# A two-layer streaming encoder on one core: squares between head units, weight sums between the first down additions, token sums first

## The chip, the core and the metric

The kernel runs on one core of a Trainium2 chip. The core has a matrix engine (TensorE, PE in the profile), a vector engine (VectorE, DVE), a scalar engine (ScalarE, ACT), GpSimd (POOL) and a queue engine for transfers (SyncE, SP). The metric is the device time of one execution in microseconds, the median of several runs. An outcome within 0.3% counts as no change.

## The reference, cut to what matters

Two layers over 576 tokens (512 of a prompt, 64 of a sample) of 1024 channels, with DFF = 2816. Each layer has two gated FFNs, a mixer and a cross attention between them, each followed by a layer norm:

```python
def layer_norm(x, g, b):
    mu = jnp.mean(xf, -1, keepdims=True)
    var = jnp.mean(jnp.square(xf - mu), -1, keepdims=True)
    return (xf - mu) * lax.rsqrt(var + LN_EPS) * g + b
def swiglu(x, w_gate, w_up, w_down):
    return (jax.nn.silu(x @ w_gate) * (x @ w_up)) @ w_down
...
    x = layer_norm(ALPHA * x + 0.5 * swiglu(x, ffn1_gate, ffn1_up, ffn1_down), g[0], b[0])
    mix, state = parallel_mixer(x, ...)
    x = layer_norm(ALPHA * x + mix, g[1], b[1])
    x = layer_norm(ALPHA * x + cross_attention(x, mem_k, mem_v, x_wq, x_wo), g[2], b[2])
    x = layer_norm(ALPHA * x + 0.5 * swiglu(x, ffn2_gate, ffn2_up, ffn2_down), g[3], b[3])
```

## The kernel before, in words

Channels lie on the 128 partitions, tokens on the free axis, in two halves of 288. To keep float32 accuracy every operand of a product is split in a high part (rounded to the matrix engine's format) and a low part (what is left); a product is three passes, high x high, high x low, low x high. The weights come as a stream of units of 128 x 1024 float32 (512 KB) through a ring of three raw buffers, `w_raw`. SP loads unit u+3 when unit u has been split (`unit_split`). POOL splits most units in `unit`: one TENSOR_SCALAR for the high part, four TENSOR_TENSOR of 128x256 for the low part, some 3.9 us; it first waits for room in the unit's home (`unit_done`, told by PE).

An FFN has 22 tiles of hidden channels. Tiles 0 to 2 are its *head*: six units (gate and up), one half of the tokens after the other, written to six PSUM banks (four of pairD, one of pairA, one of pairB for each half). ACT makes the silu of a gate bank (`silu_half`), DVE the hidden half (`hidden_half`: product with the up bank, then the low part, for which ACT's high part, `hi_half`, must be there). Tiles 3 to 20 come as *tile pairs* of gate and up: seven block products by Strassen's scheme in Winograd's form, on sums of blocks. For these DVE makes four sums of tokens once for an FFN (`tokens_made`; T1 to T4, high parts by ACT in `tokens_hi`, low parts in `tokens_lo`) and four sums of weight blocks for each tile pair (`sums`; S1 to S4, high parts by ACT in `sums_hi`, low parts by DVE in `sums_lo`); POOL makes the low parts of the three plain blocks (`pair_lo`). PE's `tile_pair` runs the products, DVE puts them together (`combine`, `hidden`). Between two pairs PE does a `down` product of eight tiles in the two double banks D0 and D1, and DVE adds each to `y` (`down_add`). `half_body(k)` is pair 3+2k, a down product, and pair 4+2k; it runs for k = 0 by itself, then in loops. Tile 21 and the last down rows are the `tail`.

A norm needs the sums of `y` and of its squares: ACT squares (`square`), POOL adds the squares (`squares_sum`, seven additions for each half of the tokens, each after ACT's next square), and PE averages both over the partitions (`stats`, L735). The statistics of the first half stand in PE's tail, those of the second half in the head of what comes next. The order on every engine is the order of the code; each engine waits for the others' semaphores only. `fi` is the FFN in a layer, `l` the layer: the first to fourth FFN are (l, fi) = (0, 0), (0, 1), (1, 0), (1, 1).

Of the lines that the change and the prediction touch: L735 is `stats`, L487 `down`, L496 the half projections of head and tail, L666 `tile_pair`; L1761 and L1769 `hidden_half` and its low part, L1779 to L1784 `tokens_made`, L1790 `tokens_lo`, L1802 to L1808 `sums`, L1816 `sums_lo`, L1868 the first down additions, L1987 the low part of a normed half; L2450 and L2457 `unit`, L2474 `pair_lo`, L2517 `squares_sum`.

## Time and profile before

| what | value |
|---|---|
| median of 3 runs | 2661.3 us (2660.62 to 2668.99) |
| the profiled execution's own time | 2672.16 us |
| its span, first to last instruction | 2670.3 us |
| PE matmuls, busy | 2463.7 us (92%) |
| DVE, busy | 1707.9 us (64%) |
| ACT, busy | 924.1 us (35%) |
| POOL, busy | 1413.9 us (53%) |
| chain that ended last | PE 71%, DVE 12%, POOL 7%, issue 6%, ACT 3% |
| transfers | 204.10 MB, 76 GB/s over the span |

Busy time is that in which an instruction of the engine was running; the chain is followed back from the last instruction to what released each one.

### The profile page before, as it was taken

How to read it: one execution, taken by the hardware profiler on the slowest of the kernel's cores; microseconds unless marked ns; L12 is line 12 of the kernel's file. 1: busy time of each engine (PE TensorE's matmuls, PEld its weight loads, DVE VectorE, ACT ScalarE, POOL GpSimd, SP SyncE). 2: the span in 40 equal slices, each digit the busy share in tenths (PEclk: the TensorE clock that was granted, in tenths of full speed). 3: DMA queues.
4: the chain of work that ended last, by engine and by line, in shares of the span. 5: the costliest groups of instructions: out<-in, count | busy, mean ns of one | idle time of the engine just before them, and what ended most of it. 6: DMA issues, size and time to landing. Idle time of an engine off the chain costs nothing.

```text
span 2670.3 us, 49634 instructions
## 1 busy us (share of the span) xinstructions
PE 2463.7 (92%) x17586; PEld 2343.7 (88%) x17586; DVE 1707.9 (64%) x2569; ACT 924.1 (35%) x1760; POOL 1413.9 (53%) x1589
## 2 busy tenths in 40 slices
PE   7999997999988889999799999979999888899998
PEld 7999996988767789999799999969887777899997
DVE  5677754653647667777367777546545476677775
ACT  3333324322325533333143333243223156233334
POOL 4466574633238445566725566736332383555564
PEclk9999998988989999999899999989889799999999
DMA  4222221212112112222202222312121121222221
GB/s 177 79 95 94 94 95 54 72 49 71 60 48 72 42 63 80 94 94 102 88 29 83 83 94 94 102 47 79 49 67 57 48 80 34 72 88 86 87 102 52
DMA packets 61114, 204.10 MB, mean 76 GB/s; under 512 B 6808, under 2 KB 13976, under 8 KB 60312
## 3 DMA queue, kind: packets, MB, share of 16 engines
q1 hardware_dynamic: 52288, 184.83, 20.3%
q10 hardware_dynamic: 8664, 17.17, 1.8%
q8 instruction: 94, 1.54, 0.2%
q14 instruction: 68, 0.56, 0.1%
HBM read 195.66 MB, written 7.88 MB: 76 GB/s over the span
## 4 chain that ended last, share of the span: by engine, by line
PE 71%; DVE 12%; POOL 7%; issue 6%; ACT 3%; ACTq 0%; DMA 0%; DVEq 0%; POOLq 0%; SPq 0%
PE pairD L487 19%; PE pairB L666 17%; PE pairA L666 13%; PE pairA L487 5%; PE pairD L496 4%; POOL w L2457 3%; PE pairB L487 2%; POOL scratch L2517 2%; PE pairB L496 1%; PE pairD L800 1%; PE pairD L802 1%; POOL t L2457 1%; PE pairA L496 1%; POOL w L2450 1%; DVE prx L2412 1%
## 5 line engine op out<-in xcount | busy, mean ns | idle before, releaser
L2474 POOL TENSOR_TENSOR w<-w_raw,w 128x256 fp32r<-128x256 f32 x360 | 311.2, 890 | 334.5 <-DVE w_0f L1808 307.6
L2457 POOL TENSOR_TENSOR w<-w_raw,w 128x256 fp32r<-128x256 f32 x556 | 471.0, 877 | 11.6
L2450 POOL TENSOR_SCALAR w<-w_raw 128x1024 fp32r<-128x1024 f32 x139 | 147.8, 1063 | 384.6 <-issue 380.2
L487 PE MATMUL pairD<-h_hi,w 128*128 128x288 f32 x1536 | 289.5, 306 | 35.6 <-DVE y L1868 19.5
L487 PEld LDWEIGHTS pairD<-h_hi,w 128*128 128x128 f32 x1536 | 240.0, 198 | 39.8 <-DVE y L1868 20.5
L666 PE MATMUL pairB<-tq,w 128*128 128x288 f32 x1728 | 247.4, 295 | 0.0
L1874 DVE TENSOR_TENSOR y<-y,pairD 128x576 f32<-128x576 f32 x256 | 192.1, 750 | 78.6 <-PE pairD L487 76.9
L666 PEld LDWEIGHTS pairB<-tq,w 128*128 128x128 f32 x1728 | 235.9, 188 | 0.0
L2474 POOL TENSOR_TENSOR e<-w_raw,e 128x256 fp32r<-128x256 f32 x72 | 66.3, 942 | 268.8 <-ACT e L1225 268.8
L487 PE MATMUL pairD<-h_hi,d 128*128 128x288 f32 x1152 | 206.1, 295 | 1.2 <-DVE y L1874 1.2
L496 PE MATMUL pairD<-x_hi,w 128*128 128x288 f32 x832 | 175.1, 302 | 22.4 <-DVE w L1717 12.3
L666 PE MATMUL pairA<-x_hi,w 128*128 128x288 f32 x864 | 188.1, 294 | 0.0
L1834 DVE TENSOR_TENSOR scratch<-scratch,pairB 128x288 f32<-128x288 f32 x216 | 97.9, 453 | 129.8 <-PE pairB L666 129.3
L487 PEld LDWEIGHTS pairD<-h_hi,d 128*128 128x128 f32 x1152 | 171.1, 188 | 2.2 <-DVE y L1874 2.1
L487 PE MATMUL pairD<-h_lo,w 128*128 128x288 f32 x768 | 170.1, 304 | 0.0
L2517 POOL TENSOR_TENSOR scratch<-scratch 128x288 f32<-128x288 f32 x112 | 98.0, 875 | 120.5 <-ACT scratch L1315 114.4
L1816 DVE TENSOR_TENSOR w<-w_0f,w 128x512 fp32r<-128x512 f32 x180 | 160.2, 890 | 0.0
L496 PEld LDWEIGHTS pairD<-x_hi,w 128*128 128x128 f32 x832 | 137.5, 192 | 25.6 <-issue 20.1
L2457 POOL TENSOR_TENSOR d<-w_raw,d 128x256 fp32r<-128x256 f32 x160 | 156.5, 1008 | 3.3
L487 PE MATMUL pairA<-x_hi,w 128*128 128x288 f32 x832 | 156.2, 306 | 0.0
L666 PEld LDWEIGHTS pairA<-x_hi,w 128*128 128x128 f32 x864 | 143.9, 188 | 0.0
L1238 ACT ACTIVATE scratch<-pairA 128x288 f32<-128x288 f32 x72 | 29.0, 403 | 305.8 <-PE pairA L666 305.8
(415 smaller groups left out, 6437.6 us busy)
## 6 DMA issues: line engine op xcount, KB each, us to landing
w_raw<-in_stream SPq DMA_DIRECT2D x348, 512.0 KB, 3.5
out_ak<-pa ACTq DMA_DIRECT2D x2, 1152.0 KB, 4.1
out_y<-y SPq DMA_DIRECT2D x8, 288.0 KB, 2.2
mem_raw<-in_mem ACTq DMA_DIRECT2D x2, 1024.0 KB, 4.8
cst<-in_consts ACTq DMA_DIRECT2D x1, 1740.0 KB, 9.4
tb_dram<-in_rel ACTq DMA_DIRECT2D x2, 768.0 KB
y<-in_x ACTq DMA_DIRECT2D x2, 576.0 KB, 7.1
y<-in_x ACTq DMA_DIRECT2D x1, 1152.0 KB, 11.2
```

What stands on the lines that cost most here:

```text
L487: ins.append(mm(out[0:m, half, 0:n], wt, mv_[:, c:c + n], start=(start and i == 0), stop=(stop and i == 2)))
L496: return [mm(out[:, 0:HT], wt, mv_[:, c], start=(start and i == 0), stop=(stop and i == 2)) for i, (wt, mv_) in enumerate(((wh, hi), (wh, ...
L666: ins.append(mm(bank.t[:, 0:HT], wt[:, k], mv_[:, k], start=(start and k == i_ == 0), stop=(k == 3 and i_ == 2), skip_group_check=not start))
L800: i = mm(o[m, cols], lhs, dT[:, h, tok], start=True, stop=(t == 0))
L1238: f(sil[1][:, 0:HT], A.bank[0].t[:, 0:HT], ACT.Copy).then_inc(m1_kept.sem, 1)
L1816: v.tensor_tensor(lo, raw, hi.bitcast(F32), ALU.subtract).then_inc(sum_lo.sem, 1)
L1834: v.tensor_tensor(out, a, b, op).then_inc(combined.sem, 1)
L1874: v.tensor_tensor(both(y[:, n]), both(y[:, n]), pair.halves(), ALU.add)\
L2450: pool.tensor_scalar(hi, w_raw[:, j], 1.0, 0.0, ALU.mult, ALU.add).then_inc(unit_hi, 1)
L2457: i_ = pool.tensor_tensor(lo[:, b], w_raw[:, j, b], hi[:, b].bitcast(F32), ALU.subtract)
L2474: i_ = pool.tensor_tensor(lo[:, c], src[:, c], hi[:, c].bitcast(F32), ALU.subtract)
L2517: pool.tensor_tensor(s2[:, c], a[:, c], sil[n % 2][:, c], ALU.add)\
```

## The change

It does five things.

1. After each FFN that units follow, POOL's two `squares_sum` calls no longer stand behind six head units, but behind the second and the fifth.
2. In `half_body(0)` DVE's sums of weights for pair 4 and their low parts stand between the eight down additions, and no longer ahead of them.
3. `tokens_made` stands ahead of an FFN's first `hidden_half` on DVE, in the order T1, T2, T3, T4; `tokens_hi` on ACT behind two silu halves.
4. `tokens_lo` is POOL's and no longer DVE's, ahead of `pair_lo` of pair 3.
5. For pair 3, sums and high parts are put in between the hidden halves in smaller lots (those that need no room earlier), and PE waits for each bank and for tokens by their number where a product needs them, and not for all four banks ahead of the pair.

```diff
+TOKENS = (T1, T2, T3, T4)
+HI_ORDER = (A11, A12, A22, *SUMS)
+HI_FIRST = (A11, S1, S3, S2, A12, A22, S4)
...
 tile_pair (PE)
+                    def emptied(bank):
+                        pe.wait_ge(bank.free.sem, bank.free.value(l, bank.n))
+                    def token_sums(n):
+                        pe.wait_ge(tx_ready.sem, tx_ready.value(l, 4 * fi + n))
+                    if first:
+                        emptied(A.bank[0])
+                    else:
                         pe.wait_ge(gate_on.sem, at(gate_on, 2, -1))
                     tell_over(part(A.bank[0], A11, x_[0][0], True))
                     if first:
-                        pe.wait_ge(tx_ready.sem, tx_ready.value(l, 4 * fi + 4))
+                        emptied(A.bank[1])
+                        token_sums(2)
...
                 def ffn(fi, u0, x_stage, h0, before, j):
                     head(u0, x_stage, [(x, fi, f) for f in range(3) for x in "gu"], before)
-                    banks_read(A, B)
                     tile_pair(u0 + 6, 3, fi)
...
 ffn (ACT)
+                    silu_half(fi, 0, 0)
+                    silu_half(fi, 1, 0)
+                    tokens_hi(fi)
+                    hi_half(fi, 0, 0)
+                    hi_half(fi, 1, 0)
+                    silu_half(fi, 2, 0)
+                    hi_half(fi, 2, 0)
+                    raw_hi(fi, 3, 0, (A11,))
+                    sums_hi(fi, 3, (0, 1, 2))
+                    silu_half(fi, 0, 1)
+                    hi_half(fi, 0, 1)
+                    raw_hi(fi, 3, 0, (A12, A22))
+                    sums_hi(fi, 3, (3,))
+                    for t in range(1, 3):
+                        silu_half(fi, t, 1)
+                        hi_half(fi, t, 1)
...
 ffn (DVE)
-                    for h in range(2):
-                        for t in range(3):
-                            if (h, t) == (0, 2):
-                                tokens_made(fi)
-                            hidden_half(fi, t, h)
-                            if (h, t) == (0, 2):
-                                tokens_lo(fi)
-                            if (h, t) == (1, 0):
-                                sums(fi, 3, 0)
-                                sums(fi, 3, 2)
-                            if (h, t) == (1, 1):
-                                for n in range(4):
-                                    sums_lo(fi, 3, n)
+                    tokens_made(fi)
+                    for t in range(3):
+                        hidden_half(fi, t, 0)
+                    sums(fi, 3, (0, 1, 2))
+                    hidden_half(fi, 0, 1)
+                    sums(fi, 3, (3,))
+                    for n in range(3):
+                        sums_lo(fi, 3, n)
+                    hidden_half(fi, 1, 1)
+                    sums_lo(fi, 3, 3)
+                    hidden_half(fi, 2, 1)
...
 half_body (DVE)
-                        if k == 0:
-                            hidden_lo(fi, t, h0, off)
-                            sums(fi, r, 0)
-                            sums(fi, r, 2)
-                        for n in range(KT):
-                            down_add(k, n, off)
-                            if n == 1 and k:
-                                hidden_lo(fi, t, h0, off)
-                            if n in (1, 2, 4, 5):
-                                sums_lo(fi, r, (1, 2, 4, 5).index(n), off)
+                        if k:
+                            for n in range(KT):
+                                down_add(k, n, off)
+                                if n == 1:
+                                    hidden_lo(fi, t, h0, off)
+                                if n in (1, 2, 4, 5):
+                                    sums_lo(fi, r, (1, 2, 4, 5).index(n), off)
+                        else:
+                            for n in range(KT):
+                                down_add(k, n, off)
+                                if n == 0:
+                                    hidden_lo(fi, t, h0)
+                                elif n < 5:
+                                    sums(fi, r, (n - 1,))
+                                else:
+                                    sums_lo(fi, r, n - 5)
...
 POOL
+                def tokens_lo(fi):
+                    for n, t in enumerate(TOKENS):
+                        hi, lo = tx[t]
+                        pool.wait_ge(tx_hi.sem, tx_hi.value(l, 4 * fi + n + 1))
+                        pool.wait_ge(tx_made.sem, tx_made.value(l, 4 * fi + (2, 4, 3, 4)[n]))
+                        pool.tensor_tensor(lo, tx_f[t], hi.bitcast(F32), ALU.subtract).then_inc(tx_ready.sem, 1)
+
                 def ffn_units(at):
                     fi = at // FFN2_AT
+                    tokens_lo(fi)
...
                 ffn_units(0)
-                units(mix, mix + HEAD)
+                units(mix, mix + 2)
                 squares_sum(0, 0)
+                units(mix + 2, mix + 5)
                 squares_sum(0, 1)
+                units(mix + 5, mix + HEAD)
...
-                if l + 1 < DEPTH:
-                    units(UNITS, UNITS + HEAD)
+                last = l + 1 == DEPTH
+                units(UNITS, UNITS + (0 if last else 2))
                 squares_sum(3, 0)
+                units(UNITS + 2, UNITS + (2 if last else 5))
                 squares_sum(3, 1)
+                units(UNITS + 5, UNITS + (5 if last else HEAD))
```

POOL behind the first FFN, before: t is the home of a tail unit, w of a head unit, `scratch` holds squares and their sums.

```order
L2457 TENSOR_TENSOR t<-w_raw,t 128x256 x4
L2450 TENSOR_SCALAR w<-w_raw 128x1024
...
L2450 TENSOR_SCALAR w<-w_raw 128x1024
L2457 TENSOR_TENSOR w<-w_raw,w 128x256 x4
L2517 TENSOR_TENSOR scratch<-scratch 128x288 x14
L2450 TENSOR_SCALAR w<-w_raw 128x1024
```

And now, at the same place:

```order
L2481 TENSOR_SCALAR w<-w_raw 128x1024
L2488 TENSOR_TENSOR w<-w_raw,w 128x256 x4
L2556 TENSOR_TENSOR scratch<-scratch 128x288 x7
L2481 TENSOR_SCALAR w<-w_raw 128x1024
...
L2488 TENSOR_TENSOR w<-w_raw,w 128x256 x4
L2556 TENSOR_TENSOR scratch<-scratch 128x288 x7
L2481 TENSOR_SCALAR w<-w_raw 128x1024
```

The fourteen additions are parted in two groups of seven, with two units ahead of the first, three between them and one behind.

DVE behind the last combination of pair 3, before (REGISTER_ALU and ISA rows are waits; `w_0f` are weight sums, `y<-y,pairD` down additions):

```order
L1847 TENSOR_TENSOR h_lo<-scratch,h_hi 128x576
L412 REGISTER_ALU
L416 REGISTER_ALU
L1802 TENSOR_TENSOR w_0f<-w_raw 128x512
L1803 TENSOR_TENSOR w_0f<-w_raw 128x512
L1805 REGISTER_ALU
L1806 TENSOR_TENSOR w_0f<-w_0f,w_raw 128x512
L1807 REGISTER_ALU
L1808 TENSOR_TENSOR w_0f<-w_0f,w_raw 128x512
L1135 ISA
L1868 SCALAR_TENSOR_TENSOR y<-y,pairD 128x576 x2
```

And now:

```order
L1866 SCALAR_TENSOR_TENSOR scratch<-scratch 128x576
L1157 ISA
L1891 SCALAR_TENSOR_TENSOR y<-y,pairD 128x576
L1871 REGISTER_ALU
L1872 TENSOR_TENSOR h_lo<-scratch,h_hi 128x576
L1891 SCALAR_TENSOR_TENSOR y<-y,pairD 128x576
L419 REGISTER_ALU
L423 REGISTER_ALU
L1833 TENSOR_TENSOR w_0f<-w_raw 128x512
L1157 REGISTER_ALU
L1891 SCALAR_TENSOR_TENSOR y<-y,pairD 128x576
```

The first down addition has moved ahead of the low hidden part and of all four sums, and each later addition stands behind one sum.

DVE at an FFN's start, before (`tq_f` are token sums, `h_lo` the low part of a hidden half):

```order
L1761 SCALAR_TENSOR_TENSOR scratch<-scratch,pairD 128x288
L1768 ISA
L1769 TENSOR_TENSOR h_lo<-scratch,h_hi 128x288
L1761 SCALAR_TENSOR_TENSOR scratch<-scratch,pairD 128x288
L1768 REGISTER_ALU
L1769 TENSOR_TENSOR h_lo<-scratch,h_hi 128x288
L1779 TENSOR_TENSOR tq_f<-y 128x1152
L1780 TENSOR_TENSOR tq_f<-y 128x1152
L1781 ISA
L1782 TENSOR_TENSOR tq_f<-y,tq_f 128x1152
```

And now:

```order
L1808 TENSOR_TENSOR tq_f<-y 128x1152
L1809 ISA
L1810 TENSOR_TENSOR tq_f<-y,tq_f 128x1152
L1811 TENSOR_TENSOR tq_f<-y 128x1152
L1812 REGISTER_ALU
L1813 TENSOR_TENSOR tq_f<-y,tq_f 128x1152
L1157 ISA
L1162 REGISTER_ALU
L1790 SCALAR_TENSOR_TENSOR scratch<-scratch,pairD 128x288
```

The four token sums have moved ahead of the first hidden half, which frees the first bank; their four low parts (128x1152 each) are gone from DVE and stand on POOL ahead of pair 3's plain blocks.

## Rows read from the trace of the kernel before

**Rows 1.** Waits of PE, whole span: total us, times, longest us.

```profile
PE pairA L735 <- POOL scratch L2517: 57.5, 11, 18.0
PE pairD L487 <- DVE y L1868: 19.5, 4, 4.9
...
PE pairA L666 <- DVE scratch L1761: 16.9, 4, 7.1
```

**Rows 2.** Timeline of POOL after FFN one: start, us, instruction [idle before].

```profile
395.48 1.04 POOL L2450 TENSOR_SCALAR w<-w_raw 128x1024 fp32r<-128x1024 f32 x1
...
404.09 1.26 POOL L2450 TENSOR_SCALAR w<-w_raw 128x1024 fp32r<-128x1024 f32 x1
...
420.09 0.79 POOL L2517 TENSOR_TENSOR scratch<-scratch 128x288 f32<-128x288 f32 x1
421.43 5.46 POOL L2517 TENSOR_TENSOR scratch<-scratch 128x288 f32<-128x288 f32 x6 [0.55 <-ACT scratch L1315]
439.87 0.81 POOL L2517 TENSOR_TENSOR scratch<-scratch 128x288 f32<-128x288 f32 x1 [12.98 <-ACT scratch L1315]
...
474.66 1.05 POOL L2450 TENSOR_SCALAR w<-w_raw 128x1024 fp32r<-128x1024 f32 x1 [23.88 <-issue]
```

**Rows 3.** Timeline of PE at the same place.

```profile
427.02 1.32 PE L735 MATMUL pairA<-scratch,cst 128*128 128x288 f32 x2 [17.95 <-POOL scratch L2517]
...
432.89 0.30 PE L496 MATMUL pairD<-h_hi,t 128*128 128x288 f32 x1
...
464.63 0.29 PE L496 MATMUL pairB<-x_hi,w 128*128 128x288 f32 x1
```

**Rows 4.** Timeline of PE in the last FFN's tail, behind which no units follow.

```profile
2636.50 0.65 PE L735 MATMUL pairA<-scratch,cst 128*128 128x288 f32 x2
...
2640.63 0.29 PE L496 MATMUL pairD<-h_hi,t 128*128 128x288 f32 x1
```

**Rows 5.** Timeline of DVE at the start of FFN two.

```profile
929.29 0.76 DVE L1987 TENSOR_TENSOR x_lo<-y,x_hi 128x576 fp32r<-128x576 f32 x1 [1.08 <-ACT x_hi L1337]
...
934.09 1.36 DVE L1779 TENSOR_TENSOR tq_f<-y 128x1152 f32<-128x1152 f32 x1 [0.20 <-DVE h_lo L1769]
...
938.02 1.36 DVE L1784 TENSOR_TENSOR tq_f<-y,tq_f 128x1152 f32<-128x1152 f32 x1
...
941.44 5.17 DVE L1790 TENSOR_TENSOR tq<-tq_f,tq 128x1152 fp32r<-128x1152 f32 x4
```

**Rows 6.** Timeline of PE in FFN two: second half's head, pair 3, down product.

```profile
934.76 0.29 PE L496 MATMUL pairD<-x_hi,w 128*128 128x288 f32 x1
...
958.58 0.60 PE L666 MATMUL pairA<-x_hi,e 128*128 128x288 f32 x1 [4.47 <-DVE scratch L1761]
...
980.00 0.85 PE L487 MATMUL pairD<-h_hi,w 128*128 128x288 f32 x2 [4.89 <-DVE y L1868]
```

**Rows 7.** Timeline of DVE at that down product.

```profile
974.66 1.23 DVE L1802 TENSOR_TENSOR w_0f<-w_raw 128x512 f32<-128x512 f32 x1
...
979.21 1.41 DVE L1868 SCALAR_TENSOR_TENSOR y<-y,pairD 128x576 f32<-128x576 f32 x2
```

**Rows 8.** Stretches: length, busy (instructions) of PE, PEld, DVE, ACT, POOL, granted clock, DMA.

```profile
980.00:983.40 3.40, 3.40 (x14) 3.40 (x15) 1.32 (x3) 0.00 (x0) 0.56 (x1) 0.50 0.43 139
983.40:991.00 7.60, 7.60 (x59) 7.60 (x58) 5.88 (x8) 1.68 (x3) 3.99 (x5) 1.00 0.19 76
```

**Rows 9.** DVE beside POOL and alone; POOL by groups, 414 to 427 us.

```profile
19.35 1.76 DVE L1717 TENSOR_TENSOR w<-w_raw,w 128x1024 fp32r<-128x1024 f32 x1
22.51 1.23 DVE L1717 TENSOR_TENSOR w<-w_raw,w 128x1024 fp32r<-128x1024 f32 x1 [1.40 <-POOL w L2457]
...
955.48 0.69 DVE L1816 TENSOR_TENSOR e<-e_0f,e 128x512 fp32r<-128x512 f32 x1
...
L2457 POOL TENSOR_TENSOR w<-w_raw,w 128x256 fp32r<-128x256 f32 x8 | 5.5, 722 | 0.2
```

**Rows 10.** Transfers issued, whole span: times, size, us to landing.

```profile
w_raw<-in_stream SPq DMA_DIRECT2D x348, 512.0 KB, 3.5
```

More of the change, by code:

```diff
@@ L671, in tile_pair @@
                     unit_there(u + 1, BODY * off)
-                    if not first:
+                    def emptied(bank):
[5 more added lines that the diff above has]
+                    else:
                         pe.wait_ge(gate_on.sem, at(gate_on, 2, -1))
@@ L680, in tile_pair @@
                     part(A.bank[1], S2, tx[T2], True)
-                    if not first:
+                    if first:
+                        emptied(B.bank[0])
+                    else:
                         pe.wait_ge(combined.sem, at(combined, 5, -1))
                     part(B.bank[0], S1, tx[T1], True)
-                    if not first:
+                    if first:
+                        emptied(B.bank[1])
+                        token_sums(3)
+                    else:
                         pe.wait_ge(combined.sem, at(combined, 5, 0))
@@ L1285, in half_body @@
                             raw_hi(fi, r)
[L1286 to L1287 removed]
+                            sums_hi(fi, r, range(4))
                         if more:
@@ L1797, in sums @@
                     raw = sums_f[(t - 3) % 2]
[L1798 to L1808 removed]
+                    for n in which:
+                        if n == 0:
+                            raw_there(dve, l, u, off)
+                            raw_there(dve, l, u + 1, off)
+                            if t > 3:
+                                room(dve, l, u, off)
+                        if n == 3 and t == 3:
+                            room(dve, l, u, off)
+                        if n >= 2:
+                            dve.wait_ge(sum_made.sem, at(sum_made, 4, (1, 3)[n - 2]))
+                        out, a, b = ((raw[S1], up[:, 0:4], up[:, 4:8]), (raw[S3], g[:, 0:4], up[:, 0:4]),
+                                     (raw[S2], raw[S1], g[:, 0:4]), (raw[S4], raw[S2], g[:, 4:8]))[n]
+                        v.tensor_tensor(out, a, b, ALU.add).then_inc(sum_made.sem, 1)
                 def sums_lo(fi, t, n, off=0):
```

88 lines of the change are left out of this document (35 added, 53 removed).

## The prediction

> **What bounds the kernel.** I read the waits of TensorE first [rows 1]. TensorE (PE) is busy 92% of the span, so only time in which it stands still, or runs at its lower clock, can be won. Three of its waits belong to places that the change touches: the statistics of a norm (L735) wait 57.5 us for GpSimd (POOL), the first down product (L487) 19.5 us for VectorE (DVE), and the first product of tile pair 3 (L666) 16.9 us for DVE. That is 93.9 us. Then I read the timeline around one place of each kind, and last the granted clock there.
>
> *Norm after an FFN.* At the end of the first FFN PE reached the statistics at 409.07 (427.02 less the 17.95 that it waited) [rows 3]. What it waited for is the last of seven additions of squares on POOL. These began only at 420.09, since POOL first split six head units, begun at 395.48 [rows 2]. Three of the 11 waits in the row are of this size (18.0 at most; 3 x 18 = 54 of 57.5). After the last FFN no units follow, and PE went into the same two statistics without a wait [rows 4].
>
> *First down product.* DVE did four weight sums from 974.66 to 979.21, and only then the first additions of the down product [rows 7]. PE stood for 4.89 until the first of these freed a bank [rows 6]; 19.5 over four FFNs.
>
> *Tile pair 3.* PE stood 4.47 before it [rows 6], for the last hidden half, which in DVE's order stands behind four sums and their low parts; 7.1 in the first FFN [rows 1], and 5.3 in the other two together (16.9 less both).
>
> *Clock.* After these waits the granted clock is 0.50: 14 matmuls in 3.40 us, against 59 in 7.60 at 1.00 [rows 8]. So 0.24 us a matmul instead of 0.13, 14 x 0.11 = 1.5 us for such a stretch, taken as the same in the other FFNs, which goes with the wait if the wait becomes short. During the 18 us wait too the clock fell, and from 427.02 to the end of the next projection took 5.87 [rows 3], after the last FFN 4.13 [rows 4]: 1.7 us more.
>
> **The change, part by part.**
>
> *A. Squares between head units.* No addition is added or removed. Before the first seven stand now two units and not six. The third unit began at 404.09 [rows 2], so the additions begin there and, at the pace of before (420.09 to 426.89, 6.8 us), end at 410.9; statistics at 411.05, a wait of 2.0 instead of 17.95: 16.0 us. The inputs are there: ScalarE (ACT) waits only for POOL. With 1.7 us of clock that is 17.7. What is late next: three units (11.7 us at the 3.9 of a unit) now stand between the two groups, until 422.6. The second group's first addition was at 439.87 [rows 2] and comes 17 us earlier, at 422.9: just in time, and that group has gaps in it. The sixth unit follows at some 434 to 438; PE took it at 464.63 [rows 3], now 447.6, so 9 us to spare. The next unit waited 23.88 us for room anyway [rows 2]. Queued behind POOL's wait for squares are these units and the loads of the three raw buffers behind them; their slack is the same 9 us. A price: POOL's splits now run beside DVE's norm chain, which had POOL idle. I take 1 us each. (17.7 - 1.0) x 3 = 50; the bounds are 45 (no clock back, 1 us each lost) and 53.
>
> *C. Sums between the first down additions.* After the change the first addition stands directly behind the hidden product, so PE's third piece of the down product is not held. DVE then needs for each of the next pieces an addition (0.7 [rows 7]) and a sum (0.69 alone [rows 9], 1.2 while POOL splits [rows 7]): 1.9 us at most, PE 12 x 0.13 = 1.6. Over four pieces DVE falls behind by at most 4 x 0.3, of which two banks of head start cover most; I count 0.4 of waits. The fourth sum now ends some 3.5 us later than before, thus POOL's last piece of pair 4 too, and the load of the next pair behind it; pair 4's second combination then meets PE within 1 us. I count 0.8 for it. Gain for each FFN 4.9 + 1.5 of clock - 1.2 = 5.2, in four 21. Bounds: 10 (half of the wait comes back, no clock) and 27.
>
> *B. Tokens first, low parts by POOL, waits by bank.* The four low parts leave DVE: 5.2 us in the row [rows 5]; the four token sums that stay have the same size and take 5.3, from 934.09 to 939.38. On POOL no row has this size. From below: 256 columns take 0.722 [rows 9], 288 take 0.79 [rows 2], 0.0021 us a column, so 1152 take 2.6; by the whole ratio 4.5 x 0.72 = 3.2. I take 2.6, 10.4 in all. They hide beside PE's head (6 units x 24 x 0.13 = 19 us for each half of the tokens), but they hold POOL until about 945 in the second FFN, pair 3's low parts after them until 955, when PE ended its head at 954.1 (958.58 less 4.47 [rows 6]).
>
> They also meet DVE. A DVE subtraction with two inputs in SBUF took 1.76 beside POOL's splits and 1.23 alone [rows 9]: 0.53 more, not twice as long. So DVE seems to wait for one POOL instruction of 0.72 to end, and with instructions of 2.6 it would wait up to 2.6. The Trainium skill, page "SBUF — State Buffer", section on SBUF's two sides, says the same: a DVE operation with two SBUF inputs and a GpSimd one that reads SBUF exclude each other for a whole instruction, they do not share. By that rule this part of the change is worth less than by an even sharing, and the trace agrees with it. Shared evenly at the row's ratio of 1.43, the waits below would be 1 us shorter in two FFNs, and B 12 instead of 10.
>
> In the second FFN DVE is free for the tokens at 930.05 [rows 5]. It does the first three until 934.0, waits 2.3 to 2.6 for POOL's first low part, and ends the fourth at 937.8; only then comes the first hidden half, at 938.2. PE wants its bank at 934.76 [rows 6]: a new wait of 3.4 us. Each of the three low hidden halves then waits for one POOL instruction, so DVE ends its sums near 955, the last hidden half near 958. PE ends its head at 957.5 and starts pair 3 there, 1.1 us earlier than 958.58. The fourth FFN is the same; in the third PE's head begins late enough (its wait there was 0.8) and all of 0.8 is won. In the first, the tokens are there from the start, and the same chain, begun earlier, ends 1.6 us behind PE's head: 5.5 of the 7.1 are won, and 1 of clock. Sum 6.5 + 2 x 1.1 + 0.8 = 9.5, say 10; bounds 0 and 20 (all of the 16.9, with clock).
>
> **Sum.** 50 + 21 + 10 = 81 us. The profiled execution's own time is 2672.2 for a span of 2670.3, 10.9 above the median of the runs, 2661.3, which is chance of an execution and not of this sum. So 2672.2 becomes 2591, and the median 2661.3 - 81 = 2580.
>
> **Rivals.**
>
> *1. POOL's long instructions cost what they bring.* At 3.2 us each, all of them meeting a DVE instruction, PE's new wait is 4.1 in two FFNs, and pair 3 starts no earlier than now; the first FFN wins 1.7. B is then about 2, and with the clock fallen in the new waits about -1. For it: the 1.76. Against: only low parts made while DVE works count. Time 2661.3 - 50 - 21 + 1 = 2591.
>
> *2. The norm's stall only moves.* POOL's three units between the groups are slowed by DVE and end 4 to 6 us late, and the second statistics wait that long. For it: a POOL subtraction has to let DVE's pass as well, 0.5 us each time, and twelve of them stand there, 6 us. Against: the gaps in the second group, and DVE's norm operations that read PSUM, which were not slowed. 3 x 5 = 15: 2595.
>
> *3. All gives way.* No new waits and the clock stays up: A 53, C 27, B 20, thus 2561.
>
> *4. Slower.* The units behind POOL's second wait come late: POOL waits in the second group for squares that ACT and DVE make, and the sixth unit and all loads stand behind it. Up to 9 us late costs nothing; each us beyond costs 3. To eat 81 us it must be 9 + 27 = 36 us late; at 40, 2672. Only if that group waited for something that itself needs the unit; the order of the code shows no such ring of waits.
>
> *5. Nothing comes of it,* because another limit lies just behind. The loads do not: 348 of 3.5 us are 1218 us of 2670 [rows 10]. In the steady pairs of tiles PE has no wait of size, so what is won ahead of them stays won. 2661.
>
> **Chances.** My forecast 0.60, with a range of its own of 2571 to 2588; rival 1 0.17; 2 0.10; 3 0.09; 4 and 5 0.02 each. The range of 2563 to 2600 leaves out a part of 3 and of 2, and 4 and 5. Within 0.3% (8 us, about what a measurement of this kernel can tell from no change) 0.02, faster 0.96, slower 0.02. The likeliest is 2580.
>
> **What the new profile would show.** A: PE's wait of the statistics for POOL falls from 57.5 to 5 to 10 us; the additions of squares begin right behind two units; the clock is 1.00 there. C: no wait of PE of 4.9 for the first down addition; about a microsecond of small ones. B: POOL has 16 subtractions of 1152 columns at 2.3 to 3.3 us; PE waits some 3 us for a hidden half in the middle of the head in the second and fourth FFN, and less than 1.5 before pair 3 in all. Wrong would be a wait of PE over 5 us at the second statistics, or for a unit in the mixer's head, or combinations that hold pair 4.

## The result, and the profile after

The changed kernel takes 2581.5 us (median of 4 runs, 2563.5 to 2587.1) against 2661.0 for the kernel before (median of 4): a ratio of 0.9685, with a 95% interval of 0.963 to 0.974. It was timed twice more beside the experiments: 0.9679 (0.964 to 0.9718) and 0.9712 (0.968 to 0.9745). The prediction was 2580, the range 2563 to 2600.

The first lines of the page of the profiled execution (2586.45 us): the span, and the busy time of each engine.

```profile
span 2584.5 us, 49650 instructions
...
PE 2448.7 (95%) x17586; PEld 2334.2 (90%) x17586; DVE 1721.8 (67%) x2553; ACT 922.8 (36%) x1760; POOL 1475.1 (57%) x1605
```

Before, the span was 2670.3 us and PE was busy for 2463.7. So PE stood idle for 206.6 us then and for 135.8 now: 70.8 of the 85.8 us between the two profiles are idle time, and 15.0 are busy time: the same 17586 matmuls with less time at the half clock. This split carries everything below, since the idle time of a program turned out to be steady and the clock's part not. "Idle" is always span less PE's busy time.

The waits of PE after: total us, times, longest.

```profile
PE pairA L757 <- POOL scratch L2556: 10.8, 10, 2.8
PE pairD L503 <- DVE scratch L1790: 7.6, 3, 3.6
...
PE pairD L503 <- DVE y L1979: 4.4, 2, 2.2
...
PE pairA L673 <- POOL w L2505: 2.3, 1, 2.3
```

Beside [rows 1]: the statistics waited 57.5 us and wait 10.8. The first down addition (19.5) is gone from the list. Pair 3 waited 16.9 in four places and waits 2.3 in one. New is the second line, the wait for a hidden half in the middle of the head.

*At the norm after the first FFN.* POOL's timeline: start, us, instruction, what it waited for.

```profile
386.92 1.35 POOL L2481 TENSOR_SCALAR w<-w_raw 128x1024 fp32r<-128x1024 f32 x1
388.35 3.59 POOL L2488 TENSOR_TENSOR w<-w_raw,w 128x256 fp32r<-128x256 f32 x4
391.89 0.80 POOL L2556 TENSOR_TENSOR scratch<-scratch 128x288 f32<-128x288 f32 x1
393.25 5.62 POOL L2556 TENSOR_TENSOR scratch<-scratch 128x288 f32<-128x288 f32 x6 [0.56 <-ACT scratch L1344]
...
411.29 1.33 POOL L2556 TENSOR_TENSOR scratch<-scratch 128x288 f32<-128x288 f32 x1
413.18 2.13 POOL L2556 TENSOR_TENSOR scratch<-scratch 128x288 f32<-128x288 f32 x2 [0.56 <-ACT scratch L1344]
```

And PE's, at the first statistics, then where it waits for the norm's second half.

```profile
399.00 0.75 PE L757 MATMUL pairA<-scratch,cst 128*128 128x288 f32 x2 [2.44 <-POOL scratch L2556]
...
418.35 0.43 PE L503 MATMUL pairD<-x_hi,w 128*128 128x288 f32 x1 [2.22 <-DVE y L1979]
```

The additions stand directly behind the second unit and PE waits 2.44 us, where it waited 17.95 [rows 3]. The second group starts late too (411.29, behind three units), but its statistics wait for nothing here; PE waits 2.22 a little before them for an addition of DVE. That wait is not new: at the same place of the kernel before it was 1.66.

*In the second FFN.* DVE's timeline from the tokens on.

```profile
894.55 0.76 DVE L2018 TENSOR_TENSOR x_lo<-y,x_hi 128x576 fp32r<-128x576 f32 x1 [1.08 <-ACT x_hi L1366]
895.51 1.36 DVE L1808 TENSOR_TENSOR tq_f<-y 128x1152 f32<-128x1152 f32 x1 [0.20 <-DVE x_lo L2018]
896.90 1.36 DVE L1810 TENSOR_TENSOR tq_f<-y,tq_f 128x1152 f32<-128x1152 f32 x1
898.18 1.35 DVE L1811 TENSOR_TENSOR tq_f<-y 128x1152 f32<-128x1152 f32 x1
899.45 3.79 DVE L1813 TENSOR_TENSOR tq_f<-y,tq_f 128x1152 f32<-128x1152 f32 x1
903.16 0.44 DVE L1790 SCALAR_TENSOR_TENSOR scratch<-scratch,pairD 128x288 f32<-128x288 f32 x1
```

POOL beside it, and POOL's subtractions of this size in all, by groups (busy us, mean ns of one).

```profile
898.43 3.59 POOL L2517 TENSOR_TENSOR tq<-tq_f,tq 128x1152 fp32r<-128x1152 f32 x1 [15.34 <-DVE tq_f L1810]
903.38 8.30 POOL L2517 TENSOR_TENSOR tq<-tq_f,tq 128x1152 fp32r<-128x1152 f32 x3 [1.36 <-DVE tq_f L1813]
...
L2517 POOL TENSOR_TENSOR tq<-tq_f,tq 128x1152 fp32r<-128x1152 f32 x16 | 46.9, 2954 | 60.5 <-DVE tq_f L1810 44.8 <-ACT tq L1236 11.7 <-DVE tq_f L1813 4.1
```

PE there: the wait in the head, pair 3, and the down product.

```profile
903.84 0.60 PE L503 MATMUL pairD<-x_hi,w 128*128 128x288 f32 x1 [3.64 <-DVE scratch L1790]
...
925.88 0.29 PE L673 MATMUL pairA<-x_hi,e 128*128 128x288 f32 x1
...
937.03 0.43 PE L494 MATMUL pairD<-h_hi,w 128*128 128x288 f32 x2
```

The fourth token sum takes 3.79 us where the three ahead of it take 1.36 at most. POOL's subtraction ended at 902.02 (898.43 + 3.59), and the sum ended 1.22 us later, about its own length. The hidden half that PE needs stands behind it. Pair 3 then starts without a wait (4.47 before [rows 6]), and so does the down product. DVE at that down product:

```profile
938.82 0.76 DVE L1891 SCALAR_TENSOR_TENSOR y<-y,pairD 128x576 f32<-128x576 f32 x1 [0.34 <-PE pairD L494]
...
940.41 0.76 DVE L1891 SCALAR_TENSOR_TENSOR y<-y,pairD 128x576 f32<-128x576 f32 x1 [0.16 <-PE pairD L494]
941.08 1.01 DVE L1833 TENSOR_TENSOR w_0f<-w_raw 128x512 f32<-128x512 f32 x1
942.01 0.74 DVE L1891 SCALAR_TENSOR_TENSOR y<-y,pairD 128x576 f32<-128x576 f32 x1
942.68 1.26 DVE L1833 TENSOR_TENSOR w_0f<-w_raw 128x512 f32<-128x512 f32 x1
943.86 0.74 DVE L1891 SCALAR_TENSOR_TENSOR y<-y,pairD 128x576 f32<-128x576 f32 x1
...
946.78 0.75 DVE L1891 SCALAR_TENSOR_TENSOR y<-y,pairD 128x576 f32<-128x576 f32 x1 [0.23 <-PE pairD L494]
```

Beside [rows 7] the sums now lie between the additions, and the releaser in brackets is PE: DVE waits for PE's products, not PE for DVE. Last, stretches by length, busy time (instructions) of PE, PEld, DVE, ACT, POOL, granted clock and DMA: behind the first statistics of each of the three norms, behind the new wait, and at the down product.

```profile
399.00:402.40 3.40, 3.40 (x22) 3.19 (x23) 2.03 (x4) 1.25 (x4) 3.32 (x5) 1.00 0.00 0
...
1268.75:1272.15 3.40, 3.40 (x11) 2.83 (x12) 1.04 (x3) 0.65 (x2) 3.32 (x5) 0.54 0.00 0
1677.87:1681.27 3.40, 3.40 (x11) 2.83 (x12) 1.18 (x3) 0.62 (x3) 3.32 (x5) 0.52 0.00 0
...
903.84:910.00 6.16, 6.16 (x26) 6.16 (x26) 4.28 (x4) 1.81 (x5) 6.16 (x3) 0.50 0.00 0
...
937.03:949.77 12.74, 12.74 (x98) 12.74 (x97) 11.49 (x16) 4.78 (x8) 5.47 (x6) 1.00 0.10 34
```

At the down product, with no wait ahead, the clock is at its upper level (2.4 GHz, 1.00), where it was 0.50 before [rows 8]. Behind the new wait of 3.64 us it is at the lower (1.2 GHz, 0.50) for 26 matmuls. Behind the statistics it came back at one place of three only: waits of 2.44, 2.83 and 2.44 us, then 22 matmuls at 1.00, 11 at 0.54 and 11 at 0.52. So the length of the wait alone does not tell the clock behind it.

### The profile page after: what moved, and what is told of

It reads as the page before. It is cut to its first block, busy times and chain, and to the rows that moved or that the text cites. A ratio compares the mean times of both kernels' runs of the same rounds, so it can differ in the third digit from the quotient of the medians.

```text
span 2584.5 us, 49650 instructions
## 1 busy us (share of the span) xinstructions
PE 2448.7 (95%) x17586; PEld 2334.2 (90%) x17586; DVE 1721.8 (67%) x2553; ACT 922.8 (36%) x1760; POOL 1475.1 (57%) x1605
## 4 chain that ended last, share of the span: by engine, by line
PE 76%; DVE 10%; POOL 5%; issue 4%; ACT 2%; DVEq 0%; ACTq 0%; POOLq 0%
PE pairD L494 20%; PE pairB L673 17%; PE pairA L673 13%; PE pairD L503 6%; PE pairA L494 5%; PE pairB L494 2%; POOL scratch L2556 2%; PE pairB L503 2%; PE pairD L822 1%; PE pairA L503 1%; PE pairD L824 1%; POOL t L2488 1%; POOL w L2488 1%; DVE prx L2443 1%; DVE y L2014 1%
## 5 line engine op out<-in xcount | busy, mean ns | idle before, releaser
L2505 POOL TENSOR_TENSOR w<-w_raw,w 128x256 fp32r<-128x256 f32 x360 | 319.6, 914 | 309.2 <-DVE w_0f L1833 271.0
L2488 POOL TENSOR_TENSOR w<-w_raw,w 128x256 fp32r<-128x256 f32 x556 | 476.6, 888 | 11.6
L494 PE MATMUL pairD<-h_hi,w 128*128 128x288 f32 x1536 | 280.1, 299 | 16.1 <-DVE kw L2251 6.3
L494 PEld LDWEIGHTS pairD<-h_hi,w 128*128 128x128 f32 x1536 | 231.8, 191 | 19.3 <-issue 8.4
L2505 POOL TENSOR_TENSOR e<-w_raw,e 128x256 fp32r<-128x256 f32 x72 | 67.4, 956 | 145.9 <-ACT e L1248 145.9
L2556 POOL TENSOR_TENSOR scratch<-scratch 128x288 f32<-128x288 f32 x112 | 99.1, 885 | 84.8 <-ACT scratch L1344 79.0
L673 PEld LDWEIGHTS pairA<-x_hi,w 128*128 128x128 f32 x864 | 143.9, 188 | 0.0
L494 PEld LDWEIGHTS pairA<-x_hi,w 128*128 128x128 f32 x832 | 129.6, 197 | 2.1 <-issue 1.2
```

Source lines behind the costliest of these rows:

```text
L494: ins.append(mm(out[0:m, half, 0:n], wt, mv_[:, c:c + n], start=(start and i == 0), stop=(stop and i == 2)))
L673: ins.append(mm(bank.t[:, 0:HT], wt[:, k], mv_[:, k], start=(start and k == i_ == 0), stop=(k == 3 and i_ == 2), skip_group_check=not start))
L2488: i_ = pool.tensor_tensor(lo[:, b], w_raw[:, j, b], hi[:, b].bitcast(F32), ALU.subtract)
L2505: i_ = pool.tensor_tensor(lo[:, c], src[:, c], hi[:, c].bitcast(F32), ALU.subtract)
L2556: pool.tensor_tensor(s2[:, c], a[:, c], sil[n % 2][:, c], ALU.add)\
```

## The experiments

Two questions were open after the result. Do the three parts give what the steps of the prediction gave them, alone and together? And what are the remaining waits (10.8 us at the statistics, 7.6 in the heads, 4.4 for y) made of? Each kernel's idle time comes from its own page, one execution each, and its ratio is against the kernel before on the same chip. The changed kernel's own idle time, for comparison, is 132.6 to 135.8 us (three profiles).

### The parts alone

**Squares alone.** The kernel before, with the additions of squares moved (the same after FFN two of each layer, where the last layer has no units).

```diff
-                units(mix, mix + HEAD)
+                units(mix, mix + 2)
                 squares_sum(0, 0)
+                units(mix + 2, mix + 5)
                 squares_sum(0, 1)
+                units(mix + 5, mix + HEAD)
```

> Only the squares' sums of the norm after an FFN are moved on Pool (2 head units, sum, 3, sum, 1), nothing else is changed. Theory (each stall is worth what it takes from TensorE, whatever the other parts do): the profile after shows 15.8, 15.3 and 14.6 us gained at the three statistics, less about 1 us given back a few us later each time, so 43 to 46 us less than the kernel before, a time near 2616; the three waits at the statistics (57.5 us in all before) fall to 8 to 11 us. Rival (the step at the statistics leans on the other two parts, which leave Pool and VectorE further ahead when the tail starts): the gain is under 38 us, and the waits at the statistics stay above 15 us in all.

Measured: 2620.2 us against 2661.8, 41.6 less, ratio 0.9839 (0.9802 to 0.9876). Its waits:

```profile
PE pairD L487 <- DVE y L1868: 19.5, 4, 4.9
...
PE pairA L666 <- DVE scratch L1761: 16.5, 4, 6.8
PE pairA L735 <- POOL scratch L2517: 10.9, 11, 2.4
```

The statistics wait 10.9 us, the two waits of the other parts are as they were. Idle time is 2625.0 - 2463.0 = 162.0 us, 44.6 less than before. So the stall is gone whatever the other parts do, and the rival falls. PE's busy time fell by 0.7 us only: of the clock nothing came back in this execution, and the median, 3 us short of the idle time won, gives no sign of it either. Yet at two of its three statistics the clock had come back (22 matmuls in 3.40 us at 1.00); at the third, behind the same wait of 2.44 us, it had not:

```profile
1711.49:1714.89 3.40, 3.40 (x10) 2.82 (x11) 1.05 (x3) 0.62 (x3) 3.32 (x5) 0.52 0.01 2
```

What was won at two places must have been lost elsewhere; where was not traced.

**Down alone.** The kernel before, with DVE's first half body reordered.

```diff
-                        if k == 0:
-                            hidden_lo(fi, t, h0, off)
-                            sums(fi, r, 0)
-                            sums(fi, r, 2)
+                        for n in range(KT):
+                            down_add(k, n, off)
+                            if n == 0:
+                                hidden_lo(fi, t, h0)
+                            elif n < 5:
+                                one_sum(fi, r, n - 1)
+                            else:
+                                sums_lo(fi, r, n - 5)
```

> Only VectorE's weight sums of the fourth pair in the first half body are moved between the down additions (4 places), nothing else is changed. Theory (the stall is all of it): TensorE's waits for VectorE's first down addition (19.5 us in all before) are gone, and with the granted clock that stays up the kernel is 25 to 30 us faster (2631 to 2636), as the sum of 6.7, 7.3, 7.9 and about 6 us between the two profiles says. Rival (the profile after shows more than the part does, because the clock's dips fell otherwise in that one execution): only the waits and the 1.5 us of half clock behind each come back, 4 x (4.9 + 1.5 - 1.2) = 21 us or less, a time of 2640 or more.

Measured: 2633.3 us, 28.4 less, ratio 0.990 (0.9861 to 0.994). No wait for a first down addition is left; those of the statistics (57.5) and of pair 3 (16.9) are unchanged. Idle time is 2625.6 - 2438.6 = 187.0, 19.6 less: all of the 19.5 us and nothing given back. That, and not the time, speaks against the rival: the interval of the ratio, 16 to 37 us, holds its 21 too. The other 9 us of the median would be clock; the interval is too wide to show how many. The profiled execution (2627.4) was a lucky one and that of the kernel before (2672.2) an unlucky one; by the two profiles alone the part would be worth 44.7 us.

**Tokens alone.** The changed kernel, with the squares and the first half body as in the kernel before.

```diff
-                units(mix, mix + 2)
-                squares_sum(0, 0)
-                units(mix + 2, mix + 5)
-                squares_sum(0, 1)
-                units(mix + 5, mix + HEAD)
+                units(mix, mix + HEAD)
+                squares_sum(0, 0)
+                squares_sum(0, 1)
...
+                        if k == 0:
+                            hidden_lo(fi, t, h0, off)
+                            sums(fi, r, (0, 1))
+                            sums(fi, r, (2, 3))
```

> Only the token sums, their low parts on Pool, the smaller lots of the third pair and the waits by bank are new; squares and the first half body are as in the kernel before. Theory (nearly all of it lies in the first FFN): pair 3 of the first FFN starts near 55.1 instead of 60.56 us, the second and fourth FFN lose 3.6 us in their head and get it back at pair 3, so 6 to 10 us less than before, a time of 2651 to 2655. Rival (the loss in the head is real and only hidden by the other parts): the second and fourth FFN end 3 us or more behind the kernel before each, and the gain is under 3 us, a time of 2658 or more.

Measured: 2654.5 us, 7.2 less, ratio 0.9971 (0.9945 to 0.9997). Idle time is 2665.8 - 2466.8 = 199.0, 7.6 less. Its waits name the three places:

```profile
PE pairD L503 <- DVE scratch L1790: 7.3, 2, 3.7
...
PE pairA L673 <- POOL w L2497: 2.3, 1, 2.3
```

Pair 3 waits 14.6 us less (16.9 [rows 1] to 2.3), the heads 7.3 us more. Half of what this part wins it loses again. The time alone would not tell this part from no change (the ratio is 0.3% under 1, and the interval is 1 to 15 us); the idle time and its three waits do.

**All again.** The changed kernel, on the same chip as the three.

> The changed kernel once more, beside the three parts on the same chip. Theory (the parts add): its gain is the sum of the three gains within 5 us, near 80 us. Rival (they overlap or help one another): it differs from the sum by more than 8 us. A third reading, that the 5.5 us between the two profiles that no part explains are the clock's doing, would show as executions of this one kernel that differ by more than 10 us while each of the parts' differ by less.

Measured: 2576.9 us (2560.1 to 2582.9), 84.8 less. The sum of the parts is 41.6 + 28.4 + 7.2 = 77.2, so 7.6 are over: more than the 5 of the first theory, less than the 8 of its rival. Each of these medians has an interval of 7 to 11 us to either side, so the times decide nothing. Idle time settles it. All again has 2567.7 - 2434.9 = 132.8, 73.8 less than before, and the parts have 44.6 + 19.6 + 7.6 = 71.8. The parts add. The third reading was half right: executions of one kernel do differ by 22.8 us, but those of each part do as well (19.6, 26.0 and 28.8).

### What the remaining waits are

Four of these kernels (fourth late, low pieces, squares one, low on DVE) ran on another chip than the parts, with no run of the changed kernel beside them. The intervals of their ratios (0.9669 to 0.9719) all overlap with those of the changed kernel (0.9679 to 0.9712): the times rank none of them, and what is said of them rests on idle time and on the waits.

**Fourth late.** The first hidden half no longer stands behind the fourth token sum.

```diff
                     inc(v.tensor_tensor(raw[T3], y_[0][1], y_[1][1], ALU.subtract), tx_made)
+                    hidden_half_top(fi, 0, 0)
                     dve.wait_ge(tx_made.sem, tx_made.value(l, 4 * fi + 2))
                     inc(v.tensor_tensor(raw[T4], y_[1][0], raw[T2], ALU.subtract), tx_made)
...
-                    tokens_hi(fi)
+                    tokens_hi(fi, (0, 1, 2))
                     hi_half(fi, 0, 0)
+                    tokens_hi(fi, (3,))
```

> The changed kernel, but VectorE makes the fourth token sum behind the first hidden half of the head, and ScalarE its high part behind that half's high part. Theory (the 3.6 us waits in the heads of the second and fourth FFN come from that one sum, queued ahead of the hidden half and itself waiting for Pool's 1152-column low part): these waits (7.3 us in all) fall under 1 us, TensorE's idle time falls by 6 to 7 us and the time by 6 to 10 us. Rival (what is gained in the head is lost at pair 3, since its weights are ready no earlier: Pool's last low part ended 4.3 us before pair 3 began in the second FFN): new waits at pair 3, idle time changed by less than 3 us.

Measured: 2574.1 us, ratio 0.9681 (0.9622 to 0.974), idle time 2587.2 - 2459.1 = 128.1. The waits in the heads are gone altogether, but at pair 3 of the second FFN stands

```profile
930.08 0.40 PE L673 MATMUL pairA<-x_hi,e 128*128 128x288 f32 x1 [1.95 <-POOL w L2513]
```

and 1.86 in the fourth. Of 7.3 us half was given back (3.8), as the rival has it; the rest stayed. The idle time is 4.5 to 7.7 us under the changed kernel's, where the theory had 6 to 7 and the rival under 3.

**Low pieces.** POOL's low parts in four instructions each.

```diff
-                        pool.tensor_tensor(lo, tx_f[t], hi.bitcast(F32), ALU.subtract).then_inc(tx_ready.sem, 1)
+                        for k in range(4):
+                            i_ = pool.tensor_tensor(lo[:, k], tx_f[t][:, k], hi[:, k].bitcast(F32), ALU.subtract)
+                        i_.then_inc(tx_ready.sem, 1)
```

> The changed kernel, but each of Pool's four token low parts is four subtractions of 288 columns instead of one of 1152. Theory (VectorE and Pool shut each other out for whole instructions: the fourth token sum began 0.08 us after the third and ended 1.22 us after Pool's 1152 columns): with pieces of 0.7 us VectorE waits for one piece, the fourth sum takes 1.9 to 2.4 us instead of 3.8, and the waits in the heads of the second and fourth FFN fall from 3.6 to between 1.8 and 2.6 us each; the hidden half's low parts in the first FFN take at most 1.5 us (2.17, 1.84 and 1.66 in the profile after). Rival (the two engines share, element by element, and both run slower): total work is the same, so the sum still takes 3.4 us or more, and the waits stay at 3.4 to 3.8 us. Time: 2 to 4 us less than the changed kernel by the first, no change by the second.

Measured: 2573.1 us, ratio 0.9669 (0.9607 to 0.9731), idle time 2575.5 - 2447.1 = 128.4. DVE's timeline in the second FFN:

```profile
901.24 1.97 DVE L1813 TENSOR_TENSOR tq_f<-y,tq_f 128x1152 f32<-128x1152 f32 x1
903.13 0.44 DVE L1790 SCALAR_TENSOR_TENSOR scratch<-scratch,pairD 128x288 f32<-128x288 f32 x1
904.77 0.93 DVE L1798 TENSOR_TENSOR h_lo<-scratch,h_hi 128x288 fp32r<-128x288 f32 x1 [1.20 <-ACT h_hi L1230]
```

The same fourth sum takes 1.97 us instead of 3.79, and the low parts of the hidden halves in the first FFN 0.74, 0.75 and 0.56 instead of 2.17, 1.84 and 1.66; PE's waits in the heads are 1.8 instead of 3.6. POOL works on as many columns as before, so an even sharing, which would leave all of this as it was, falls. What counts is how long one instruction of POOL is.

**Squares one.** One head unit before the first group, four before the second.

```diff
-                units(mix, mix + 2)
+                units(mix, mix + 1)
                 squares_sum(0, 0)
-                units(mix + 2, mix + 5)
+                units(mix + 1, mix + 5)
```

> The changed kernel, but Pool does one head unit instead of two before the first half's squares, and four instead of three before the second's. Theory (Pool comes to the squares late by a unit: the first square is there at 386.9 us and its first sum begins at 391.9): the sum of the first half ends before TensorE's block at 396.6 us, the three waits of 2.4, 2.8 and 2.4 us at the statistics fall under 0.5 us, idle time falls by 6.5 to 8 us. Rival (the unit put back is needed): TensorE waits for a unit's split in the next head at each of the two places where a head follows, 1 us or more each, or the second half's sum comes late, and idle time falls by less than 4 us.

Measured: 2581.7 us, ratio 0.9719 (0.9659 to 0.978), idle time 2579.1 - 2442.8 = 136.3: nothing won, though the waits at the statistics did fall as the theory says.

```profile
PE pairD L503 <- DVE y L1979: 10.6, 5, 4.4
...
PE pairA L757 <- POOL scratch L2556: 2.9, 6, 0.9
...
PE pairB L757 <- POOL scratch L2556: 2.2, 2, 2.0
```

No unit is late, but the rival had a second half, and that one came true: the second half's sum is late. At the norm between the layers its statistics (pairB) wait 2.02 us, 0.21 in the changed kernel, and the wait for y, 2.2 at each of the two other places, is 4.4 now. ScalarE's timeline, then DVE's, at that place:

```profile
408.93 0.69 ACT L1366 ACTIVATE x_hi<-y 128x576 fp32r<-128x576 f32 x1
412.90 0.78 ACT L1344 ACTIVATE scratch<-y 128x288 f32<-128x288 f32 x2 [3.28 <-POOL scratch L2556]
413.58 1.13 ACT L1361 ACTIVATE y<-y,prm 128x288 f32<-128x288 f32 x2
414.74 0.68 ACT L1366 ACTIVATE x_hi<-y 128x576 fp32r<-128x576 f32 x1
...
415.46 0.76 DVE L2018 TENSOR_TENSOR x_lo<-y,x_hi 128x576 fp32r<-128x576 f32 x1 [1.79 <-ACT x_hi L1366]
416.13 0.45 DVE L1979 SCALAR_TENSOR_TENSOR y<-y,pairD 128x288 f32<-128x288 f32 x1
```

Read backwards: PE wants a bank that the addition at 416.13 and the next one empty; they stand behind a low part that waits for ScalarE's high part; this stands behind a square that waited 3.28 us for POOL's first addition of the second group, and POOL was still splitting units.

**Squares one, three.** One unit, first group, three units, second group, two units.

```diff
-                units(mix, mix + 2)
+                units(mix, mix + 1)
                 squares_sum(0, 0)
-                units(mix + 2, mix + 5)
+                units(mix + 1, mix + 4)
                 squares_sum(0, 1)
-                units(mix + 5, mix + HEAD)
+                units(mix + 4, mix + HEAD)
```

> The changed kernel, but Pool does one head unit before the first half's squares and three before the second's, so that two are left behind them (changed kernel: 2, 3, 1; the try with 1, 4, 1 gave back at VectorE's y at 418 us what it won at the statistics). Theory (Pool was late at the second half too: its fourth unit ended at 411.6 us in that try, 4.6 us after the first square; ScalarE's third square waited for Pool's sum, the high part of x was queued behind it, and VectorE's addition behind that): the waits at the statistics stay under 0.5 us each and the waits for y in the second half's last blocks (2.2 us each in the changed kernel, 4.4 in that try) fall under 1 us; TensorE's idle time is 9 to 12 us less than the 133 to 136 us of the changed kernel. Rival (VectorE's own work between the two halves sets the end of that stretch): the waits for y stay above 2 us, idle time is at most 4 us less.

Measured: 2576.4 us, ratio 0.9674 (0.9639 to 0.971), idle time 2574.9 - 2447.4 = 127.5. That is 8.8 less than with one and four, and 5.1 less than the changed kernel on the same chip (132.6, below): between theory and rival. The first halves' statistics wait 2.9 us in all, those of the second 0.7, but the wait for y stays at 1.98 and 1.93. The chain just read is cut: no wait of ScalarE or DVE for the other stands there, and DVE works without a pause from 407.64 to 416.06. Two of its rows:

```profile
412.97 1.57 DVE L1990 TENSOR_TENSOR scratch<-scratch,y 128x288 f32<-128x288 f32 x2
414.45 0.75 DVE L2018 TENSOR_TENSOR x_lo<-y,x_hi 128x576 fp32r<-128x576 f32 x1
```

So POOL's lateness made the other 2.4 us, and for the last 2 the rival is right: it is DVE's own work, in its order.

**Low on DVE.** The four low parts are DVE's, behind its third hidden half, and POOL's function is gone.

```diff
                     for t in range(3):
                         hidden_half(fi, t, 0)
+                    tokens_lo(fi)
                     sums(fi, 3, (0, 1, 2))
```

> The changed kernel, but the four token low parts are VectorE's again, behind the third hidden half. Theory (the move to Pool is what lets pair 3 of the first FFN start near 55.1 us: VectorE is spared four subtractions of 1.2 to 1.4 us): pair 3 of the first FFN starts 3 us or more later, the waits in the other heads fall from 3.6 to about 2.3 us (the fourth token sum takes 1.3 us), idle time is up by 1 to 5 us. Rival (the order and the smaller lots are what counts, and Pool's long subtractions cost as much as they spare): pair 3 of the first FFN starts within 1 us of 55.1, idle time falls by 2 us or more.

Measured: 2579.3 us, ratio 0.970 (0.9639 to 0.9762), idle time 2578.3 - 2450.5 = 127.8, 5 to 8 less than the changed kernel's. My theory fell: idle time was to rise. Pair 3 of the first FFN starts at 56.36, after a wait of 3.0 instead of 2.3; that is 1.2 us later than in the changed kernel (55.14), not 3, and a little more than the rival's 1. The waits in the heads are 1.2 each. The fourth token sum takes 1.35 there. That the low parts moved to POOL is thus worth 1 us in the first FFN and costs 2.4 in each of two others. These places make some 4 us of the 5 to 8.

**All best.** Squares one and three, fourth late and low on DVE together.

> The changed kernel with three things together: squares after one and after three more head units, the fourth token sum and its high part behind the first hidden half, the token low parts on VectorE again. Theory (the waits are separate places, so they add): idle time 133 to 136 us less 7 (heads of the second and fourth FFN), less 7.5 (statistics), less 4 (y in the second half), plus 1 (pair 3 of the first FFN) = 115 to 119 us, and a time 15 to 20 us under the changed kernel's on the same chip, if the clock's dips stay as they are. Rival (work that VectorE has again in the head makes pair 3 late once the head waits no longer): waits of 1 us or more at pair 3 of the second and fourth FFN, idle time above 122 us.

Measured: 2563.0 us (2549.1 to 2570.0), ratio 0.9636 (0.9603 to 0.9668), idle time 2547.1 - 2426.5 = 120.6. That is a little above the 115 to 119 of the theory (2 us of the wait for y stay at each place, as in the try before) and below the 122 of its rival; pair 3 of the second and fourth FFN does not wait. It is faster than both kernels.

**All third.** The changed kernel on that same chip.

> The changed kernel once more, beside the two that go further. Theory (idle time is a property of the program, the clock's dips are not): TensorE's idle time is 133 to 136 us again, and single executions differ by 10 us or more from one another, with the mean granted clock. Rival (the 86 us between the first two profiles hold luck in the waits too): idle time outside 130 to 139 us.

Measured: 2586.6 us (2581.0 to 2590.1), ratio 0.9712 (0.968 to 0.9745), idle time 2585.6 - 2453.0 = 132.6. With 132.8 and 135.8 it is the third reading of one number; the executions differ by 9.1 us here and by 22.8 in all again. All best lies 23.7 us under it, more than the 15 to 20 expected; 12.0 of them are idle time, and the other 11.7 would be the clock's; medians of the changed kernel itself differ by 9.7.

## Why the prediction was right

The mechanism was right: each stall had the cause that the prediction gave it, and each gave way at its own place. In idle time the terms make 45 + 14.8 + 8.5 = 68.3 us, and 70.8 to 74.0 were measured in the three profiles. That the median then lay 1.5 us from the forecast is luck: three measurements of this kernel had medians of 2576.9, 2581.5 and 2586.6, and the errors of the terms partly cancel. By parts:

**A, forecast 50.** The idle time was forecast as 3 x (16.0 - 1.0) = 45 and is 44.6. With squares alone the waits at the statistics fell by 46.6 us, so 2.0 us were given back where 3 were forecast: 0.9 is the wait for y (3.3 before in three places, 4.2 now) and 0.6 the second statistics (0.4 and 1.0), which were forecast just in time. The wait left is 2.44 instead of 2.0. "The clock is 1.00 there" held at one of three places in the profile after and at two of three with squares alone, and in the sum nothing of it is seen: alone the part gave 41.6. The term that failed is "with 1.7 us of clock", 5.1 us in all.

**C, forecast 21.** Forecast idle time 4 x (4.9 - 1.2) = 14.8, measured 19.6. The 0.4 and 0.8 given back were not there: DVE kept up, with additions of 0.75 and sums of 0.7 to 1.26, and waited for PE in between. The clock behind the first down product is 1.00, where it was 0.50, so the 1.5 us at each place are there. The median's 28.4 lies above the upper bound of 27, but its interval is 16 to 37; and 27 is not the sum of its own terms, 4 x (4.9 + 1.5) = 25.6.

**B, forecast 10.** Measured 7.2, idle 7.6: in the first FFN 7.15 - 2.28 = 4.9 (forecast 5.5), in the second and fourth 4.47 - 3.64 = 0.8 each (1.1), in the third 0.8 (0.8). The new wait was forecast at 3.4 us, with its place and its cause, and is 3.64. The half clock that stood behind pair 3 there (14 matmuls in 3.40 us) stands behind the new wait now, again 14 in 3.40. POOL's subtraction of 1152 columns was taken as 2.6 us; three in a row took 8.30 in the second FFN, 2.8 each, and the mean of all 16, with their waits for DVE, is 2.95. "Less than 1.5 before pair 3 in all" was wrong for the first FFN (2.28), and did not fit the prediction's own 1.6 for it. What PE waits for there is not VectorE's chain either but GpSimd's low part of a plain block (L2505), which had itself waited 3.68 us for ScalarE's high part.

**Clock.** In all some 12 us were forecast (5.1 + 6 + 1). By the median of all again it is 84.8 - 73.8 = 11, but PE's busy time fell by 15.0, 28.8 and 10.7 us in the three profiles, so no run shows the total to better than that. Of its places C's are seen and A's only in part.

**Exclusion.** The prediction weighed an even sharing of DVE and POOL (waits 1 us shorter) against exclusion by whole instructions, and took the second. The pieces show it: 3.79 against 1.97 us for the same instruction. The Trainium skill, page "SBUF — State Buffer", section on SBUF's two sides, has the same rule, and this case's traces agree with it. DVE operations with one input in PSUM took 0.44 us beside POOL's subtraction as elsewhere.

**The rivals.** Rival 1 (POOL's long instructions cost what they bring) had the right mechanism and too high a price: the move of the low parts is a loss of 5 to 8 us of idle time against leaving them on DVE, but the part as a whole still wins 7. That comes from its order, its smaller lots and its waits by bank; which of the three gives how much was not tested. (In rival 4 the sum for 40 us late is 2673, not 2672.) Rival 2's stall did not move to the second statistics (0.4 us before and after). Neither slower nor nothing was near.

## What to carry to other kernels

In a kernel whose bound engine is busy 95% of the time, read an edit's worth from that engine's idle time, not from a run: here a part worth 7 us stands in a spread of 29. What the clock gives is not in idle time and has to be looked up place by place. An instruction that is moved to an idle engine still costs if the two engines shut each other out; keep such instructions short, or leave them where they were. And when a wait at one place is cut, follow the queue backwards from the next one: with in-order engines the second half's wait went through a square, a high part and a low part before it reached TensorE.

## What had not been expected of the hardware

The time of one program follows its clock, execution by execution. Seventeen executions of the kernel before on one chip took 2647.8 us (mean granted clock 0.962) to 2676.9 (0.952), twelve of tokens alone 2640.6 (0.964) to 2669.5 (0.950). The waits do not move with it: in three profiles of the changed kernel PE's idle time was 135.8, 132.8 and 132.6 us, while its busy time for the same 17586 matmuls was 2448.7, 2434.9 and 2453.0. Why the clock falls in one execution at a place where it does not in another stays open; so does why squares alone got none of it back in its sum.

Nor does the same wait always bring the same clock. In four profiles (the changed kernel's three and squares alone) PE waited 2.43 to 2.83 us at the three statistics, and in the 3.4 us behind them the granted clock was 1.00 five times, 0.61 and 0.64 once each, and 0.52 to 0.58 five times. Behind the wait of 3.64 us in the second FFN's head 26 matmuls took 6.16 us in the profile after instead of 26 x 0.13 = 3.4, so the wait cost 2.8 us on top of its 3.64; in all again 35 took the same 6.16 us, at 0.72.
